# Attention inside a trunk layer: where the value products and the inverse spread of a head pair stand

**Profile.** One profiled execution on the slowest core, in us unless ns is written; L12 is line 12 of the kernel. 1 busy time (PEld: TensorE's weight loads), 2 busy tenths in 40 slices (PEclk: granted clock), 3 DMA queues, 4 the chain that ended last, 5 costly groups with the idle time before them and its releaser, 6 DMA issues.

```text
span 1052.7 us, 11769 instructions
## 1 busy us (share of the span) xinstructions
PE 993.3 (94%) x4340; PEld 594.3 (56%) x4340; DVE 515.0 (49%) x1018; ACT 233.0 (22%) x464; POOL 265.0 (25%) x268
## 2 busy tenths in 40 slices
PE   8999999999999999999999999999999987878794
PEld 7666666655555677777777777745584332323231
DVE  3378652245645345667667555537673321321232
ACT  3223330124555311111111111112111111211111
POOL 0333310011530143444365334200010211211101
PEclk9999999999999999999999999999989998989899
DMA  9835356000000371221311411274378999999995
GB/s 369 321 138 208 120 198 232 1 6 2 1 1 1 101 290 50 64 87 50 101 50 61 167 63 61 79 277 163 119 295 354 321 402 402 396 427 400 403 408 171
DMA packets 37625, 193.65 MB, mean 184 GB/s; under 512 B 7658, under 2 KB 12458, under 8 KB 27712
## 3 DMA queue, kind: packets, MB, share of 16 engines
q1 hardware_dynamic: 32800, 182.31, 45.0%
q0 software_dynamic: 4624, 10.06, 3.9%
q10 hardware_dynamic: 144, 0.52, 0.1%
HBM read 185.50 MB, written 14.09 MB: 190 GB/s over the span
## 4 chain that ended last, share of the span: by engine, by line
PE 79%; DMA 12%; DVE 3%; issue 2%; ACT 2%; SPq 1%; POOL 0%; POOLq 0%; DVEq 0%; ACTq 0%
PE psum L1110 23%; PE psum L1144 7%; PE psum L867 7%; PE psum L1328 7%; PE psum L1186 7%; DMA r_bv<-in_w_e 4%; DMA r_w<-in_w_e 3%; PE psum L960 3%; PE psum L1344 3%; PE psum L1044 3%; PE psum L1060 2%; DMA consts<-in_consts 2%; DMA r_w<-h_scratch,tab 2%; PE psum L1071 2%; PE psum L989 2%
## 5 line engine op out<-in xcount | busy, mean ns | idle before, releaser
L1110 PE MATMUL psum<-r_h,r_w 128*128 128x320 f32 x512 | 143.6, 433 | 0.0
L2604 POOL TENSOR_TENSOR r_w<-r_w 128x512 f32<-128x512 f32 x64 | 84.7, 1331 | 221.6 <-PE psum L1110 154.3
L1110 PEld LDWEIGHTS psum<-r_h,r_w 128*128 128x128 f32 x512 | 97.1, 190 | 40.6 <-issue 0.3
L1110 PE MATMUL psum<-r_ys,r_w 128*128 128x320 f32 x384 | 111.2, 432 | 0.0
L1110 PEld LDWEIGHTS psum<-r_ys,r_w 128*128 128x128 f32 x384 | 73.0, 190 | 30.4
L1613 ACT ACTIVATE r_bv<-r_bv 128x320 f32<-128x320 f32 x64 | 30.1, 470 | 238.8 <-DVE r_bv L2141 238.8
L2632 POOL DMA_INDIRECT out_y<-r_bv,tab x17 | 26.8, 1577 | 203.1 <-DVE r_bv L2405 203.1
L1186 PE MATMUL psum<-r_w,r_bv 128*128 128x512 f32 x160 | 72.2, 597 | 0.0
L2150 DVE TENSOR_TENSOR r_t<-psum,r_t 128x320 f32<-128x320 f32 x112 | 52.3, 484 | 9.3 <-PE psum L1144 8.0
L2127 DVE SCALAR_TENSOR_TENSOR r_t<-r_bv,r_t 128x320 f32<-128x320 f32 x48 | 46.8, 974 | 1.3 <-ACT r_bv L1613 1.3
L2141 DVE TENSOR_TENSOR sqbuf<-psum,r_bv 128x320 f32<-128x320 f32 x32 | 15.7, 492 | 64.3 <-PE psum L1110 64.3
(11 more groups left out here) (461 smaller groups left out, 2018.4 us busy)
## 6 DMA issues: line engine op xcount, KB each, us to landing
r_a<-in_w_ada SPq DMA_DIRECT2D x8, 2048.0 KB, 8.5
r_w<-in_w_gate SPq DMA_DIRECT2D x32, 512.0 KB, 4.6
r_a<-in_w_e SPq DMA_DIRECT2D x6, 2048.0 KB, 32.3
r_c<-in_w_e SPq DMA_DIRECT2D x5, 2048.0 KB, 31.7
r_c<-in_w_e SPq DMA_DIRECT2D x8, 1024.0 KB, 34.6
r_w<-in_w_e SPq DMA_DIRECT2D x4, 2048.0 KB
r_ys<-in_w_e SPq DMA_DIRECT2D x4, 2048.0 KB, 36.9
r_bv<-in_w_e SPq DMA_DIRECT2D x4, 2048.0 KB
```

What stands on the lines that cost most here:

```text
L1110: ins = mm(gate_bank(u, n), w[:, k, :], x[:, k, :], start=(k == 0), stop=(k == HK - 1))
L2604: g.tensor_tensor(w_mix[n], x, y, op).then_inc(s_wm, 1)
```

**Old kernel.**

- median of 3 runs: 1055.48 us (1051.69 to 1057.08)
- span of the profiled execution: 1052.7 us
- TensorE busy: 993.3 us, 94%
- VectorE busy: 515.0 us, 49%
- ScalarE busy: 233.0 us, 22%
- TensorE in the chain that ended last: 79%
- DMA in that chain: 12%
- scores (L1044), first to last start: 273.7 to 350.5 us
- value products in the units (L1071), first start: 307.9 us

**Computes.**

```python
def attend(q, k, v):
    s = jnp.einsum('bqhe,bkhe->bhqk', q, k).astype(F32) * ATTN_SCALE
    pr = jax.nn.softmax(s, axis=-1).astype(v.dtype)
    return jnp.einsum('bhqk,bkhv->bqhv', pr, v)
```

**Modification.** The value products over the five key tiles stand one by one in units 1, 3, 5, 7 and 9 of the next pair, the context product with the last of them. The inverse spread stands in unit 5, ahead of the value product there, and ScalarE takes it out in its turn of unit 4. VectorE takes the output in unit 9. The last pair's values and inverse stay where they were.

```diff
-VALUES_AT = 6
+VALUES_AT = {1: (0, 1), 3: (1, 2), 5: (2, 3), 7: (3, 4), 9: (4, TT)}
+INVERSE_AT, OUTPUT_AT = 5, 9
...
-                if i >= PER_PAIR + VALUES_AT:
-                    pe.wait_ge(s_bcd, (i - VALUES_AT) // PER_PAIR)
+                if i >= PER_PAIR + INVERSE_AT:
+                    pe.wait_ge(s_bcd, (i - INVERSE_AT) // PER_PAIR)
...
-                if i > PER_PAIR and i % PER_PAIR == VALUES_AT:
-                    values(i // PER_PAIR - 1, 0, 3)
-                    inverse(i // PER_PAIR - 1, i)
-                    values(i // PER_PAIR - 1, 3, TT)
+                p, at = i // PER_PAIR - 1, i % PER_PAIR
+                if p >= 0 and at == INVERSE_AT:
+                    inverse(p, i)
+                if p >= 0 and at in VALUES_AT:
+                    values(p, *VALUES_AT[at])
...
-                if i > PER_PAIR and i % PER_PAIR == VALUES_AT - 1:
+                if i > PER_PAIR and i % PER_PAIR == INVERSE_AT - 1:
                     take_inverse(i // PER_PAIR - 1)
...
-                if p and i % PER_PAIR == VALUES_AT:
+                if p and i % PER_PAIR == OUTPUT_AT:
                     take_output(p - 1)
```

**Estimate beforehand.** TensorE was taken to bound the kernel where the change acts. Gains of 2.6 us (second and third pairs) and 0.5 (fourth) less 1.2 waiting for gate weights gave 1.9: 1055.5 - 1.9 = 1053.6 us, range 1049.5 to 1057.5.

**After the run.** About level: a run takes 0.34% more time than it did.

| | before | after |
|---|---|---|
| median, 12 runs each | 1052.75 us (1051.16 to 1057.08) | 1056.52 us (1053.93 to 1059.45) |
| span of the profiled execution | 1052.7 us | 1053.0 us |
| first transposes of the ninth unit to the first gate product | 72.68 us | 76.76 us |
| first gate product to the end of the span | 685.2 us | 685.0 us |

The change makes the kernel slower: the ratio is 1.0034, 95% interval 1.0018 to 1.0050, or 3.8 us between the medians. The forecast was a gain of 1.9 us.

What follows compares the result with a forecast made beforehand.

Steps and rivals of the forecast that it cites:

- hidden waits of 0.1 us: Between scores and transposes of odd units, roughly 0.1 us of unrecorded TensorE wait, five times a pair, to be filled by value products.
- The amount of matmul work does not change: TensorE's matmul work stays the same; value products, about 0.86 us apiece, only move between scores and transposes of odd units.
- The copy wait of unit 7: 0.74 us TensorE idle at one transpose group after the lump, while a probability tile is copied out; a value product fills it.
- one context unit with nothing to cover the copy: A wait expected to stay in each pair, now behind the inverse, beside the exp chain after an odd unit.
- its 1.3 us: Estimated gain per pair for the second and third pairs, 2.6 us together, from filled waits.
- A gain of 0.5 us in the fourth pair: The last pair was to gain 0.5 us from filled waits, less than other pairs because spins hide part of it.
- TensorE is there after 6.1 us and waits 1.2 us: Gate start: weights load takes 7.3 us from the third value product's issue; TensorE arrives after 6.1 us, losing 1.2 us.
- The prediction's own way to the slower side: Delayed transposes delay exp, pairs gain nothing, gate load 3 to 4 us late: 1059 us; slower by over 0.5%: 0.12.

**Why the prediction was wrong.**

The forecast was a gain of 1.9 us, to 1053.6 us, and a change within 0.5% was called likely. The kernel became 3.8 us slower (ratio 1.0034, 1.0018 to 1.0050), within 0.5% but the other way. That 1056.5 us lies in the stated range, 1049.5 to 1057.5, is no sign that the mechanism was right: the sum started from 1055.5 us, the median of three runs of the kernel before, and its median over twelve is 1052.75.

**The main cause: cutting the lump of value products into five blocks costs TensorE about 0.2 us a block, most of which fills no wait; and in the last pair spins (matmuls that only keep TensorE busy) and a wait for a load come on top.** From a fixed point behind the setup to the first gate product the stretch grew from 72.68 to 76.76 us, 4.1 us. Of this the two inner pairs have 0.8 us and the last pair with the way to the gate 3.27. With the third pair's values put back as one lump and the other two spread, that last stretch was 25.17 us again, and the 3.27 were gone. Units are counted here from 0 to 9 within a pair; a step is the distance from one unit's transposes to the next one's.

**The value products were to fill hidden waits of 0.1 us between scores and transposes, in five odd units: this step failed.** The prediction read such a wait out of 1.20 us from the first score product to the transposes. In fact 0.97 us of it was the first score product, which holds TensorE 0.11 us longer after a wait on exp than without one (0.86), so that the time was lost ahead of the place where the value product now stands. The loop runs from an odd unit's transposes over ScalarE's copy of them and its next exp to the scores behind the following unit's transposes. A value product ahead of the odd transposes moves that whole chain with it: in units 3 and 5 nothing is filled, and the first score product after them still holds 0.97 us. Only unit 1 had a real wait there, 0.23 us, and its value product filled it. With the products in even units, where they lengthen the time that the exp has, the scores held 0.86 us and a pair took 22.02 in place of 22.57 us.

**"The amount of matmul work does not change": true, and yet the cost of the blocks was left out of the sum.** Value products use half the array's columns each (128*64), scores and transposes all 128 (96*128 and 128*128). In the lump this change of shape is paid once a pair, spread five times. A tiny product of half width in the kernel before cost 0.20 us more than a tiny one of full width at the same place. Four more blocks at 0.20 would be 0.8 us a pair, an estimate. In the third pair the steps to units 3, 5 and 9 show 0.23, 0.33 and 0.24 us beyond the inserted work; the step to unit 1 shows 0.02, since the block filled a wait there. Together that is 0.82 us. The Trainium skill, page "TensorEngine Tiling (Array Packing)", section Key Properties, states that changing the tiling mode, not only the tile, drains TensorE. The trace agrees in that the change costs time: it took 0.31 us in place of 0.22 to enter a tiny block of half width and 0.27 in place of 0.17 from its start to the transposes.

**The copy wait of unit 7 was to be filled: right there, and given back next door.** The step to unit 7 shrank by 0.42 us beside the inserted work, but the step to unit 6 grew by 0.53, because the wait for the copy of unit 5's transposes had been covered by the lump. The prediction named that wait ("one context unit with nothing to cover the copy") but took nothing off for it: its 1.3 us are about the 0.74 us of this copy wait and five times 0.1. The one other gain was at the step into the next pair, 1.77 to 1.25 us, 0.52 us: the last value product gives the exp time. The small rest, 0.06, is in the other even units. A pair nets 0.82 + 0.53 - 0.42 - 0.52 + 0.06, about 0.47 us slower (22.10 to 22.57), where 1.3 us faster was forecast.

**A gain of 0.5 us in the fourth pair, "where spins hide part of it": wrong by 2.5 us.** That pair became 2.04 us slower up to its last transposes: 0.47 as in the pair before it, 0.52 because no next pair follows and that gain is missing, about 1.0 for the spins in unit 7, and about 0.05 elsewhere. Those spins had stood in a wait; now they follow the value product that fills it. With the spins left out where a value product stands, the step to unit 7 went from 3.15 to 2.15 us. The kernel was no faster for it, as TensorE waited 2.39 us for the gate weights in that trace.

**"TensorE is there after 6.1 us and waits 1.2 us" for the gate weights: right, 6.3 and 1.16 us were recorded.** With only this load delayed in the kernel before, TensorE waited 1.89 us and nothing else moved. That the size fits is partly luck: the load took between 6.8 and 8.1 us in the traces.

The sum of the traces: 0.33 and 0.47 us in the two inner pairs, 2.04 in the last pair's units, 1.23 from the last transposes to the gate, together 4.07 us. The prediction's own way to the slower side, that delayed transposes delay exp until the pairs gain nothing while the load comes 3 to 4 us late, 1059 us, missed by 2.5 us where the forecast missed by 2.9. Half of it is seen: the odd transposes do carry the exp along, and the wait on it stays. But the pairs did not break even, they lost by the cost of the blocks.

What stays open: how much of the 0.20 us belongs to the change of shape itself and how much to the four short matmuls and weight loads in place of two; and whether even units with an early gate load would beat the lump, as even units alone came out level with the kernel before (1.0009, 0.9991 to 1.0027).

**What to carry to other kernels.**

Here small pieces of work filled a wait only where they stood between the start of the work that was waited for and its use; moved ahead of that start, they delayed both. Look for this in the loop before choosing the place. Matmuls that use another shape of the array were best kept together: the price of each block, about 0.2 us, stands in the distance between starts, not in any recorded idle time. Before moving the last reader of a buffer, look for the load that waits for it, and for fillers (spins) that were sized for the wait that the move fills.

**What the hardware showed unexpectedly.**

A tiny block of half-width matmuls between full-width ones cost 0.20 us more than one of full width, with no idle recorded for TensorE's matmuls there. The idle recorded for TensorE in a 22 us stretch fell from 1.12 to 0.65 us while a pair took 0.47 us longer.

A wait of 2.39 us for a load was followed by a granted clock of 0.56 to 0.59 for 4 us, a mean of the levels 1.2 and 2.4 GHz near the lower one, and the first eight gate matmuls took 4.08 us; in the 10 us before that wait TensorE had been busy but for 0.31 us. After waits of 1.16 and 1.89 us the clock stayed at 1.00 and they took 2.39. One trace each, so no limit is read from it. The Trainium skill, "TensorE: Matmul & The Clock Gate", section "HAM oscillation — how this bites in real kernels", describes waits for a DMA after which TensorE is throttled again. The trace with the wait of 2.39 us agrees in that, though this wait is shorter than the ones described there.

The load of the gate weights took 6.8 to 8.1 us from its first issue to GpSimd's first use over eight traces, with the same four pairs of transfers.
